# Second down projection of two transformer blocks: a third group of seven block products, and weight sums made elsewhere

**Profiler page.** The page is one execution under the profiler, slowest core; times in us unless marked ns, Lnnn a source line. Parts: engine busy times, 40 slices in busy tenths (PEclk is TensorE's granted clock), DMA queues, the critical chain, the costliest instruction groups (busy, mean ns, idle before and its releaser), DMA issues. The chain is left out here.

```text
span 801.5 us, 13178 instructions
## 1 busy us (share of the span) xinstructions
PE 795.6 (99%) x5164; PEld 696.8 (87%) x5164; DVE 625.1 (78%) x1035; ACT 457.2 (57%) x738; POOL 90.7 (11%) x77
## 2 busy tenths in 40 slices
PE   8999999999999999999999999999999999999998
PEld 6888888999898888899999998887778888888886
DVE  6888989785555766679999997486866898787977
ACT  6667677554535544456656563466665566555552
POOL 0001000010011302101101110011100333011100
PEclk9999999999999999999999999999999999999999
DMA  9654564557432555475687656464424666884331
GB/s 317 187 166 157 176 229 145 151 146 228 123 118 88 172 173 199 167 237 180 193 251 244 224 186 209 165 203 160 156 79 147 198 207 214 288 282 161 107 103 54
DMA packets 118125, 144.09 MB, mean 180 GB/s; under 512 B 11552, under 2 KB 86704, under 8 KB 117808
## 3 DMA queue, kind: packets, MB, share of 16 engines
q1 hardware_dynamic: 115616, 141.22, 54.7%
q10 hardware_dynamic: 2448, 2.03, 1.0%
HBM read 141.78 MB, written 1.46 MB: 179 GB/s over the span
## 5 line engine op out<-in xcount | busy, mean ns | idle before, releaser
L1754 DVE TENSOR_TENSOR panel_lo<-panel_raw,panel_hi 128x1024 fp32r<-128x1024 f32 x237 | 300.8, 1272 | 106.8 <-ACT panel_hi L1236 105.1
L652 PE MATMUL bank<-x_halves,panel_hi 128*128 128x256 f32 (+1 forms) x1536 | 367.0, 322 | 0.7 <-DVE x_halves L2222 0.7
L1236 ACT ACTIVATE panel_hi<-panel_raw 128x1024 fp32r<-128x1024 f32 (+1 forms) x239 | 252.2, 1057 | 152.9 <-PE bank L652 150.8
L652 PE MATMUL bank<-x_halves,panel_lo 128*128 128x256 f32 x1024 | 288.3, 282 | 0.0
L652 PEld LDWEIGHTS bank<-x_halves,panel_hi 128*128 128x128 f32 x1536 | 255.8, 190 | 23.3 <-issue 0.9
L652 PEld LDWEIGHTS bank<-x_halves,panel_lo 128*128 128x128 f32 x1024 | 195.0, 190 | 0.2
L652 PE MATMUL bank<-panel_hi,x_halves 128*128 128x512 f32 x384 | 122.1, 399 | 0.0
L652 PEld LDWEIGHTS bank<-panel_hi,x_halves 128*128 128x128 f32 x384 | 70.0, 188 | 14.4 <-DVE panel_lo L1754 0.6
L652 PE MATMUL bank<-panel_lo,x_halves 128*128 128x512 f32 x192 | 75.1, 391 | 0.0
L652 PE MATMUL bank<-panel_hi,act_hi 128*128 128x512 f32 x156 | 60.9, 390 | 0.2 <-DVE panel_lo L1754 0.2
L652 PE MATMUL bank<-panel_hi,act_lo 128*128 128x512 f32 x156 | 60.7, 389 | 0.0
(11 more groups left out here) (312 smaller groups left out, 1017.1 us busy)
## 6 DMA issues: line engine op xcount, KB each, us to landing
panel_raw<-in_w_in SPq DMA_DIRECT2D x35, 1024.0 KB, 5.3
panel_raw<-in_w_up SPq DMA_DIRECT2D x30, 1024.0 KB, 5.4
panel_raw<-in_w_down SPq DMA_DIRECT2D x16, 1024.0 KB, 5.0
panel_raw<-in_w_gate SPq DMA_DIRECT2D x10, 1024.0 KB, 5.4
panel_raw<-in_w_out SPq DMA_DIRECT2D x8, 1024.0 KB, 5.0
panel_raw<-in_w_in SPq DMA_DIRECT2D x11, 512.0 KB, 4.7
panel_raw<-in_w_branch_fox SPq DMA_DIRECT2D x4, 1024.0 KB, 5.0
panel_raw<-in_w_branch_gdn SPq DMA_DIRECT2D x4, 1024.0 KB, 5.0
```

The source lines that it names most:

```text
L652: return e.matmul(o, l, r, start=start, stop=stop, skip_group_check=True)
L1236: return e.activation(o, i_, ACT.Copy, scale=scale)
L1754: e.tensor_tensor(lo, raw_view(i, k0, kt), hi.bitcast(F32), ALU.subtract).then_inc(s_lo, 1)
```

**Timings so far.**

| what | value |
|---|---|
| time, median of 3 | 802.62 us (802.52 to 802.87) |
| the profiled execution: time, span | 802.98 us, 801.5 us |
| PE busy | 795.6 us (99%) |
| DVE busy | 625.1 us (78%) |
| ACT busy | 457.2 us (57%) |
| POOL busy | 90.7 us (11%) |
| granted TensorE clock | 1.000 over the span |

**Computes.**

```python
def second_block(x, norm1_g, w_in, q_norm_g, k_norm_g, rpb, w_pool, pool_scale, w_out,
              norm2_g, w_gate, w_up, w_down):
    ...
        x = x + jnp.concatenate([a, p], axis=-1) @ w_out[l]
        h2 = rms_norm(x, norm2_g[l])
        x = x + (jax.nn.silu(h2 @ w_gate[l]) * (h2 @ w_up[l])) @ w_down[l]
    return x
```

**Change tried.** K tiles 18 to 21 become a third group of seven block products; ordinary steps stay for k tiles 8 to 17 and are spread so that two come first, two last and six in between. In each group b22 now comes right behind b21, and the last four products follow each other without an ordinary step. In groups 0 and 1 the sums t1 and t3 are made by VectorE during the up projection, ahead of the block steps. In group 2 they are made by transfers: b11 and b12 are loaded, and GpSimd issues DMAs that add b12 and b22 to them. VectorE makes t2 and t4 of every group behind the splits of b22 and t3. The activation sums of the third group come from GpSimd at the start of the down projection, and their high and low parts from ScalarE and VectorE. `DOWN2_BANKS`, `block_sums` and `add_scaled_to_h` stay as they are.

```diff
@@ -87,12 +87,15 @@
-GROUPS = 2
-DOWN2_ORDER = [(8, 0), (8, 1), (12, 0), (12, 1), (16, 0), (20, 0), (16, 1), (20, 1)]
+GROUPS = (0, 4, 18)
+DOWN2_ORDER = [(8, 0), (8, 1), (12, 0), (16, 0), (12, 1), (16, 1)]
 BLOCKS = ("b11", "b12", "b21", "b22")
-GROUP_ORDER = [("b11", None, "b21", None, "b22", None, "t3", None, "t1", None, "t2", None, "t4", None),
-               ("b11", None, "b21", None, "b22", None, "t3", None, "t1", "t2", None, "t4", None, None)]
-ADDED_BEHIND = {"b11": "t1", "b21": "t3", "b22": "t2", "t3": "t4"}
+GROUP_ORDER = [(None, None, "b11", None, "b21", "b22", None, "t3", "t1", "t2", "t4"),
+               (None, "b11", None, "b21", "b22", "t3", "t1", "t2", "t4"),
+               (None, "b11", None, "b21", "b22", "t3", "t1", "t2", "t4", None, None)]
+SUM_PAIRS = [k // 2 + i for k in GROUPS for i in range(2)]
+ADDED_BEHIND = {"b22": "t2", "t3": "t4"}
+ADDS = [(g, t) for g in range(2) for t in ("t1", "t3")] + [(g, t) for g in range(3) for t in ADDED_BEHIND.values()]
 BLOCK_BANK = {"b11": ("p1",), "b21": ("down2", 0, 0), "b22": ("down2", 1, 0), "t4": ("down2", 0, 1), "t1": ("p5",),
               "t2": ("p6",), "t3": ("p7",)}
 SUM_3, SUM_1, SUM_2, SUM_4 = range(4)
...
@@ -155,7 +158,7 @@
         for s, w in enumerate(("w_gate_2", "w_up_2")):
             out.append((("up2", s, j), "norm2", "hl", w, 0, KD, j * PW, PW))
     for k, c in DOWN2_ORDER:
-        add_wide(("down2", c), "act2", "w_down_2", k, min(HALF, KF - k), c * WIDE)
+        add_wide(("down2", c), "act2", "w_down_2", k, min(HALF, GROUPS[2] - k), c * WIDE)
     return out
...
@@ -212,7 +215,9 @@
 TAPS_END = END["up", 1, KF // 2 - 1] + 1
 TAP_AT[TAPS_END] = TAP_AT.pop(TAPS_END + 1)
 TAIL_AT = {n: j for n, (s, j) in TAP_AT.items() if s == 1}
-BLOCKS_FROM = [END["up2", 1, 4], END["up2", 1, 6]]
+BLOCKS_FROM = [END["up2", 1, 4], END["up2", 1, 6], BLOCK_AT[0, "t4"] - 2]
+SUMS_FROM = [END["up2", 1, 6], END["up2", 1, 8], BLOCK_AT[1, "b22"]]
+LATE_SUMS_AT = {END["up2", 1, KF // 2 - 1] + 5 + 3 * i: 4 + i for i in range(2)}
 UP2_AT = {}
 for _j in range(KF // 2):
     for _s in range(2):
...
@@ -308,11 +313,16 @@
         poolT = at("poolT", [P, 4, T], 23.25)
         gain_final = at("gain_final", [P, D], 19.5)
         sq2 = at("sq2", [P, TT, 2, PW], 23.5)
-        block_at = [{"b11": 22, "b12": 22.5, "b21": 23, "b22": 23.5}, {"b11": 0, "b12": 0.5, "b21": 16.5, "b22": 21.5}]
-        block_raw = [{b: at(f"block_{b}_{i}", [P, HALF * PW], block_at[i][b]) for b in BLOCKS} for i in range(2)]
+        block_at = [{"b11": 22, "b12": 22.5, "b21": 23, "b22": 23.5, "t1": 21.5},
+                    {"b11": 0, "b12": 0.5, "b21": 16.5, "b22": 20, "t1": 20.5}]
+        block_raw = [{b: at(f"block_{b}_{i}", [P, HALF * PW], block_at[i][b]) for b in (*BLOCKS, "t1")} for i in range(2)]
         act_sums = [at(f"act_sums{i}", [P, 4, P], 21, skip=2048 * i) for i in range(2)]
-        act_sums_hi = at("act_sums_hi", [P, 2 * GROUPS, 4, P], 18, F32R)
-        act_sums_lo = at("act_sums_lo", [P, 2 * GROUPS, 4, P], 19.5, F32R)
+        act_sums_hi = [at(f"act_sums_hi{i}", [P, n, 4, P], unit, F32R) for i, (n, unit) in enumerate(((4, 18), (2, 2)))]
+        act_sums_lo = [at(f"act_sums_lo{i}", [P, n, 4, P], unit, F32R) for i, (n, unit) in enumerate(((4, 19), (2, 2.5)))]
+
+        def sums_of(halves_, i):
+            return halves_[i // 4][:, i % 4]
+
         sum_u, sum_v, minus_w, p5_less_v = [at(f"block_sum{i}", [P, WIDE], 1, skip=2048 * i) for i in range(4)]
         mixh, mixl = at("mix_hi", [P, KD, T], 11, F32R), at("mix_lo", [P, KD, T], 12, F32R)
         na_p = [at(f"na_p{i}", [P, TT, T], 13, skip=2048 * i) for i in range(4)]
...
@@ -593,22 +603,27 @@
         def block_rows(g, b):
             r, c = int(b[1]) - 1, int(b[2]) - 1
-            w = weights["w_down_2"][g * HALF * P:(g + 1) * HALF * P, wide(c)]
+            w = weights["w_down_2"][GROUPS[g] * P:(GROUPS[g] + HALF) * P, wide(c)]
             return w.rearrange("(k r p) c -> r p k c", r=2, p=P)[r]
         def block_view(t_):
             return t_.rearrange("p (k c) -> p k c", c=WIDE)
-        KEPT_IN = {b: b for b in BLOCKS} | {"t1": "b11", "t3": "b12", "t2": "b22", "t4": "b21"}
-        OTHER = {"t1": "b12", "t3": "b22", "t2": "b11", "t4": "b22"}
-        ADDS = list(ADDED_BEHIND.values())
+        KEPT_IN = {b: b for b in (*BLOCKS, "t1")} | {"t3": "b12", "t2": "b22", "t4": "b21"}
+        ADDENDS = {"t1": ("b11", "b12"), "t3": ("b12", "b22"), "t2": ("t1", "b22"), "t4": ("t2", "b21")}
+
+        def block_buffer(g, b):
+            return block_raw[g % 2][KEPT_IN[b]]
         def block_landed(g, b):
-            return s_block[g][int(b[1]) - 1], 32
+            row = int(b[1]) - 1
+            return s_block[g % 2][row], 32 * (g // 2 + 1) + (16 if g == 2 and row == 0 else 0)
         def block_added(g, b):
-            return s_block_add, len(ADDS) * g + ADDS.index(b) + 1
+            if g == 2 and b in ("t1", "t3"):
+                return s_block_sums_in, 32
+            return s_block_add, ADDS.index((g, b)) + 1
         def block_ready(g, b):
             return block_landed(g, b) if b in BLOCKS else block_added(g, b)
...
@@ -674,17 +689,17 @@
                 o, first, last = down2_bank(n, BLOCK_BANK[b])
                 e.wait_ge(s_lo, n)
                 for k in range(2):
-                    j = 2 * g + k
+                    i, j = 2 * g + k, SUM_PAIRS[2 * g + k]
                     if b in ("b11", "b21", "t4"):
                         x_ready_for("act2", 2 * j)
                         tile, tokens = {"b11": (2 * j, 0), "b21": (2 * j + 1, 0), "t4": (2 * j + 1, 1)}[b]
                         xh, xl = (x_[:, tile, tokens * P:(tokens + 1) * P] for x_ in (acth, actl))
                     else:
-                        if ("sums", j) not in waited:
-                            waited.add(("sums", j))
-                            e.wait_ge(s_sums_lo, j + 1)
+                        if ("sums", i) not in waited:
+                            waited.add(("sums", i))
+                            e.wait_ge(s_sums_lo, i + 1)
                         which = {"t1": SUM_1, "t2": SUM_2, "t3": SUM_3, "b22": SUM_4}[b]
-                        xh, xl = (x_[:, j, which, :] for x_ in (act_sums_hi, act_sums_lo))
+                        xh, xl = (sums_of(x_, i)[:, which, :] for x_ in (act_sums_hi, act_sums_lo))
                     for m, (xx, ww) in enumerate(((xh, hi), (xl, hi), (xh, lo))):
                         i_ = mm(o, xx, ww[:, k, :], first and k == 0 and m == 0, last and k == 1 and m == 2)
                 i_.then_inc(s_half, 1)
...
@@ -1511,16 +1526,19 @@
             def ffn2_tanh(j):
                 if j >= 4:
                     e.wait_ge(s_g_lo, j - 3)
-                    e.wait_ge(s_sums, 3 * min(j - 3, 2 * GROUPS))
+                    e.wait_ge(s_sums, 3 * min(j - 3, 4))
                 e.wait_ge(s_g_row, j + 1)
                 e.activation(f2_tanh[j % 4], ff_acc[j % 2][0], ACT.Tanh, scale=0.5).then_inc(s_g_tanh, 1)
             def ffn2_hi(j):
                 e.wait_ge(s_g_mul, j + 1)
                 copy(acth[:, 2 * j:2 * j + 2, :], f2_tanh[j % 4]).then_inc(s_g_hi, 1)
-                if j < 2 * GROUPS:
-                    e.wait_ge(s_sums, 3 * j + 3)
-                    copy(act_sums_hi[:, j], act_sums[j % 2]).then_inc(s_sums_hi, 1)
+                if j in SUM_PAIRS[:4]:
+                    act2_sums_hi(SUM_PAIRS.index(j))
+
+            def act2_sums_hi(i):
+                e.wait_ge(s_sums, 3 * i + 3)
+                copy(sums_of(act_sums_hi, i), act_sums[i % 2]).then_inc(s_sums_hi, 1)
             x_rows = a["x"][0].rearrange("(t p) d -> p t d", p=P)
             for c in range(2):
...
@@ -1719,6 +1737,8 @@
                     ffn2_low(s, j)
                 if n in TAIL2_AT:
                     ffn2_tanh(TAIL2_AT[n])
+                if n in LATE_SUMS_AT:
+                    act2_sums_hi(LATE_SUMS_AT[n])
                 if n == TOUCHES["p1",][-1]:
                     e.wait_ge(s_block_sums, 1)
                     copy(sum_u, bank_of(("p1",))).then_inc(s_u_copied, 1)
...
@@ -1728,14 +1748,16 @@
         def vector_program(e):
-            def add_block(g, b, n):
-                t_ = ADDED_BEHIND[b]
-                to = block_raw[g][KEPT_IN[t_]]
-                e.wait_ge(*block_landed(g, OTHER[t_]))
-                e.wait_ge(s_lo, n)
-                if ADDS.index(t_):
-                    e.wait_ge(s_block_add, len(ADDS) * g + ADDS.index(t_))
-                e.tensor_tensor(to, to, block_raw[g][OTHER[t_]], ALU.add).then_inc(s_block_add, 1)
+            def add_block(g, t_, n=None):
+                one, other = ADDENDS[t_]
+                for b in (one, other):
+                    e.wait_ge(*block_ready(g, b))
+                if n:
+                    e.wait_ge(s_lo, n)
+                    if (g, t_) == ADDS[4]:
+                        e.wait_ge(s_block_add, 4)
+                e.tensor_tensor(block_buffer(g, t_), block_buffer(g, one), block_buffer(g, other), ALU.add) \
```

(54 more changed lines are left out.)

**After the run.** The kernel needs nearly the same time, 0.34% more.

| kernel | median | runs | ratio to before, 95% interval |
|---|---|---|---|
| before | 802.46 us | 6 | |
| changed | 805.31 us (804.92 to 805.76) | 6 | 1.0034 [1.0023, 1.0044] |

The changed kernel is 2.8 us slower. Its profiled execution took 805.26 us with a span of 803.8 us. TensorE is busy for 794.9 us against 795.6, VectorE for 631.8 against 625.1, GpSimd for 100.4 against 90.7: less work on the busiest engine, in a longer span.

A forecast was written before the change was run, and what follows sets the result against it. TensorE was taken to bound the stage, with VectorE's queue ending 3.1 us behind its ideal end: 3.1 - 1.36 = 1.7 us slower, 1.5 taken because an old stall may go. Forecast 804.1 us, range 802.0 to 806.0.

The forecast's parts named there:

- TensorE's saving: Third group: 48 matmuls become 42, six at 0.227 us, 1.36 us less on TensorE, all that the change can return.
- a stall that the old order had early in the stage: Early in the old stage: some 0.6 us that may go, leaving 1.1 to 1.7 us slower, 1.5 taken.
- VectorE's work from the low half of the third group's b22: Kernel's end: splits, sums and adds queued on VectorE, 19.7 us, against 16.6 left on TensorE.
- TensorE's ideal end: Kernel's end: unstalled TensorE finishes 78 matmuls, 17.7 us, after b22's high half can start; VectorE ends 3.1 us behind.
- ScalarE's wait for the add of b11's bank: Third group: ScalarE's next split waits for VectorE's add to h and its own copy, 2.4 us in VectorE's queue.
- GpSimd's six late sums: Among single products every 1.36 us: holding up VectorE, another 1.5 us, 805.6 us; strongest way to a clearly slower time.
- the likeliest case: Whole kernel: 1.5 us slower, 804.1 us, without the delay from GpSimd's late sums.
- The adding transfers: Third group's sums made by DMA: no delay counted, as their buffers come free over 20 us before use.

**Why the prediction held on the end of the kernel and left a stall in the first group out of its sum.**

The change slows the kernel from 802.46 to 805.31 us because VectorE's queue, not TensorE, sets the end. The block sums, which used to lie partly under ordinary steps, now start only behind the last split, and ScalarE's wait for one of VectorE's adds stretches the queue further. With the block sums and ScalarE's copy for them left out, and all products kept, the kernel took 801.64 us, and VectorE again waited for TensorE at the end: 3.7 us hang on them. A second loss, 1.3 us, is a stall in the first group from GpSimd's late activation sums: with these left out as well the kernel took 800.39 us. Step by step from the kernel before: -2.1 (800.39 against 802.50) + 1.25 (801.64 - 800.39) + 3.67 (805.31 - 801.64) = +2.8 us. These steps add up by construction; what supports the split is that the other order gives nearly the same, 3.56 for the block sums (803.95 - 800.39) and 1.36 for the late sums (805.31 - 803.95).

Point by point:

- TensorE's saving was put at six matmuls, 1.36 us. It is there, with more than was counted: without late sums and block sums the kernel is 2.1 us faster than before. The other 0.75 us are mostly a stall that the old order had early in the stage, by the trace 0.5 us; some 0.25 us stay unexplained. The prediction named that stall at 0.6 us and took 0.2 of it into its central figure (1.7 became 1.5).
- VectorE's work from the low half of the third group's b22 to the end of the third of the four product adds was put at 19.7 us, with 2.4 us from the add of b11's bank to the next low half. The trace shows 781.00 to 800.80, 19.8 us, and 783.50 to 785.86, 2.36 us. This work was right in size and in place.
- VectorE was to end 3.1 us behind TensorE's ideal end, and the whole 3.1 was put into the time. Leaving the block sums out gave 3.7 us. The trace shows 3.2 for the queue (TensorE would end at 779.91 + 17.7 = 797.6), and 0.4 for the last stores of `h`: they landed 2.2 us after their issue, against 1.8 us in the kernel before and in the runs where TensorE ended last. The sum had no term for that. Why the stores take longer was not tested.
- ScalarE's wait for the add of b11's bank is real: with ScalarE's copy of that bank ahead of VectorE's add the kernel took 803.47 us, 1.8 us less. The other 1.8 or so of the 3.7 are the sums themselves, behind splits that leave VectorE no room.
- What failed is the sum's treatment of the first group. The prediction named GpSimd's six late sums, gave them 1.5 us, and left them out of the likeliest case. They cost 1.1 us in the trace and 1.3 to 1.4 us by the runs (803.95 us with them left out). VectorE's six operations from 749.00 on took 0.04 to 0.54 us longer each than without the sums, 1.6 us in total, and the row of products has little slack, since a product takes 1.36 us and its split 1.14.
- With that stall the predicted 804.1 would be 805.4, against 805.31 measured. So close a match is luck: TensorE's gain was counted 0.55 us too low (1.36 and 0.2 against 2.1), the end behind VectorE's queue 0.57 us too low (3.1 against 3.67), and the two cancel.
- The adding transfers cost nothing, as was said. GpSimd issued them at 762.47 and 763.40; they landed 5.9 and 9.7 us later, and ScalarE read the sums at 784.77 and 785.73, more than ten microseconds after. No engine waited for them.
- The chances were 0.47 for within 0.2% and 0.46 for slower, a forecast on the line between the two. The stall carried the time over it: without the late sums the kernel is 0.19% slower than before, with them 0.34%.
- A later idea was wrong: that the loss belonged to the third group alone. With two groups in the new order the kernel took 803.98 us, 1.4 above before; with the copy ahead of the add 802.29 us. So the wait costs in both kernels in which the last group's b11 is followed closely by a row of single products. With ordinary steps between the products, in the old kernel, ScalarE waited 1.95 us for the same add, and TensorE did not stop.

On the first-group stall, the Trainium skill, "SBUF — State Buffer", section "SBUF: two separate sides", says that VectorE and GpSimd share a pair of ports under an exclusive lock, held for a whole instruction, and that a VectorE operation with two SBUF inputs takes part in it against a GpSimd operation that reads SBUF. The traces agree that the two engines delay each other: VectorE's 1.22 us operations took up to 1.76 beside GpSimd's sums and 1.22 without them. How large the delay is differs. In the kernel before, a split took 2.31 us and GpSimd's product beside it 2.21 instead of 1.30, nearly one whole operation each. Beside the late sums, recorded at 1.2 to 1.7 us, most of VectorE's operations grew by 0.26 only, less than a block for the recorded length of one; there the measurement decides.

On the copy, the Trainium skill, "PSUM — Partial Sum Buffer", section "PSUM bank collisions raise a hardware error", says that two engines reading one bank at once (the same 32 partitions of it) raise an error. No run here lets them; the copy and the add stay ordered, and only which goes first was changed.

What stays open: whether copy first and activation sums at another time together would bring the full change under 802.5 us. If the two savings add up, 1.84 and at best 1.36 us, the estimate is 802.1. That kernel was not run.

**What to carry to other kernels.**

When a change takes a few matmuls from a TensorE-bound stage and adds work to the engines that feed it, add up each feeder's queue from the last point where it waits for TensorE to the end of the kernel; here VectorE had 19.8 us to do where TensorE had 16.6 left (78 matmuls, 17.7 us, less the 1.1 of ScalarE's split), and that turned a saving of 1.36 us into a loss. When two engines must take turns on one buffer, let the one whose queue feeds the critical path go first: that order alone was worth 1.7 to 1.8 us in two kernels. A cost that you can name and size belongs in the sum, not in the list of risks.

**What the runs showed of the hardware that was not expected.**

GpSimd's late sums on 128x128 elements took 1.32 to 1.33 us each, no less than its product on 128x512 (1.30). Six of GpSimd's sums slowed six VectorE operations by 1.6 us in total. Of the 128x1024 operations of 1.22 us, three took 1.48, one 1.76 and one 1.27; the 128x512 one went from 0.68 to 0.94. In the kernel before, one split and one GpSimd product that ran together took 1.09 and 0.91 us longer than usual. And the last two stores of `h` landed 2.1 to 2.3 us after their issue in the three kernels in which VectorE ended last, 1.8 us in the five in which TensorE did.
